# Keeping a bf16 copy of thirteen weight units in device memory for three later slots of a decoder trunk

### Which function is being tuned?

```python
def _layer(x, ...):
    h = _rmsnorm(x, norm_mix_pre[l])
    proj = h @ w_in[l]                      # x_r | q | k | v | g_A | g_B
    A = rg_lru(causal_conv4(x_r))
    B = band_attention(q, k, v)             # window 128
    m = (sigmoid(g_A) * (A @ w_lru_o[l]) + sigmoid(g_B) * (B @ w_attn_o[l])) @ w_out[l]
    x = x + _rmsnorm(m, norm_mix_post[l])
    u = causal_conv3(_rmsnorm(x, norm_ffn_pre[l]) @ w_up[l])
    return x + _rmsnorm((gelu(u_gate) * u_val) @ w_down[l], norm_ffn_post[l])
```

### Which lines change?

While slot 0 runs, the units numbered 10 to 22 in order of first use are written from their ring slots to a new bf16 tensor `wkeep` in device memory. They are units of layer 0: `w_in` 6, 7, 10 to 13, 16 and 17, all four of `w_lru_o` and the first of `w_attn_o`. SyncE issues these stores: when its list reaches the first item that uses unit n, it waits until unit n+3 has landed and stores that one. The load that takes a ring slot next (unit n+7) also waits for the store out of it. In slots 1, 4 and 5 the loads of the same thirteen units, 39 in all, read `wkeep` (512 KB of bf16) and not the fp32 source (1 MB). What TensorE computes stays the same.

```diff
+AHEAD = 3
+FIRST_KEPT = 10
+LAST_KEPT = 23
...
+    wkeep = nc.dram_tensor("wkeep", [30, 128, 2048], BF16, kind="Internal").ap()
...
+    w_kept = [sg.sig("w_kept%d" % i, 16) for i in range(RING)]
...
+    kept = {u[1:]: number[u] for u in units if u[0] == 0 and FIRST_KEPT <= number[u] < LAST_KEPT}
+    first_use = {}
+    for s, item in work:
+        for u in units_of(s, item):
+            first_use.setdefault((s,) + u, (s, item))
...
                 if n >= RING:
                     pool.wait_ge(filled.at("unit", *units[n - RING]))
-                e.dma_start(out=wslots[n % RING][:], in_=src[l * per + i]).then_inc(w_in[n % RING].tick(*units[n]), 16)
+                    if units[n - RING][0] == 0 and units[n - RING][1:] in kept:
+                        pool.wait_ge(w_kept[n % RING].at(units[n - RING][1:]))
+                copied = s and (name, l, i) in kept
+                if copied:
+                    pool.wait_ge(w_kept[kept[name, l, i] % RING].at((name, l, i)))
+                e.dma_start(out=wslots[n % RING][:], in_=wkeep[kept[name, l, i]] if copied else src[l * per + i]).then_inc(w_in[n % RING].tick(*units[n]), 16)
...
         for s, item in work:
+            for u in units_of(s, item):
+                n = number[(s,) + u] + AHEAD
+                if s == 0 and first_use[(s,) + u] == (s, item):
+                    for m in range(0 if n == AHEAD else n, n + 1):
+                        if FIRST_KEPT <= m < LAST_KEPT:
+                            v = units[m]
+                            sp.wait_ge(w_here(*v))
+                            e.dma_start(out=wkeep[m], in_=wslots[m % RING][:]).then_inc(w_kept[m % RING].tick(v[1:]), 16)
             if item[0] in do:
                 do[item[0]](s, *item[1:])
-        for z in [ls_out, pl_out, kv_out, knew_out, cache_out, ys_out, pf_out] + x_st + sf_out:
+        for z in w_kept + [ls_out, pl_out, kv_out, knew_out, cache_out, ys_out, pf_out] + x_st + sf_out:
             sp.wait_ge((z.sem, z.count))
```

### Where does the old version spend its time?

How to read it: one execution, slowest core, us unless ns; L and a number is a source line. 1 busy time by engine, 2 the same in 40 slices (tenths; PEclk the granted TensorE clock), 3 DMA queues, 4 the chain that set the end, 5 groups by cost and what they waited for, 6 DMA issues and landing times.

```text
span 2622.4 us, 47457 instructions; the slowest of 8 cores (2592.0 to 2622.4 us)
## 1 busy us (share of the span) xinstructions
PE 2476.3 (94%) x14744; PEld 1224.5 (47%) x14744; DVE 1831.2 (70%) x3302; ACT 1582.1 (60%) x2717; POOL 694.0 (26%) x1256
## 2 busy tenths in 40 slices
PE   6799989999979999999999999999999999999997
PEld 3455445444435544444444444444444444445444
DVE  5757777558875577765887568884787658785891
ACT  5845458555674554765549555684567655594662
POOL 2312652123232165211322113211232113221230
PEclk9999999999989999999999999999999999999999
DMA  9899897999969778899998999899999999989898
GB/s 203 142 170 167 136 166 141 182 165 156 161 127 188 152 140 155 161 191 184 147 178 151 191 196 160 154 191 168 175 168 171 185 189 158 163 165 192 157 153 177
DMA packets 128004, 437.55 MB, mean 167 GB/s; under 512 B 15248, under 2 KB 23824, under 8 KB 127248
## 3 DMA queue, kind: packets, MB, share of 16 engines
q0 software_dynamic: 91584, 333.49, 77.2%
q1 hardware_dynamic: 35024, 100.06, 13.2%
q10 hardware_dynamic: 1152, 0.96, 0.1%
HBM read 729.46 MB, written 46.56 MB: 296 GB/s over the span
## 4 chain that ended last, share of the span: by engine, by line
PE 70%; ACT 8%; DMA 7%; issue 6%; DVE 5%; POOL 3%; DVEq 0%; ACTq 0%; SPq 0%; POOLq 0%
PE ps L676 65%; DMA wslot<-wup_r 3%; ACT Sb L1353 2%; DMA xin<-xp 2%; PE ps L692 1%; ACT L1067 1%; POOL cvs L1904 1%; DMA wslot<-wdn_r 1%; PE ps L906 1%; POOL tmps L1902 1%; PE ps L956 1%; PE ps L978 1%; DMA wslot<-win_r 1%; DVE Pn L1708 1%; PE ps L755 1%
## 5 line engine op out<-in xcount | busy, mean ns | idle before, releaser
L676 PE MATMUL ps<-h,wslot 128*128 128x512 bf16 x6224 | 1415.4, 381 | 28.3 <-DMA wslot<-wup_r 11.5
L676 PEld LDWEIGHTS ps<-h,wslot 128*128 128x128 bf16 x6224 | 597.2, 98 | 722.1 <-issue 54.1
L1554 DVE SCALAR_TENSOR_TENSOR cvr<-ps,smalls,cvr 128x512 f32<-128x512 f32 x1024 | 699.8, 744 | 139.2 <-ACT cvr L1235 137.8
L1235 ACT ACTIVATE cvr<-ps,smalls 128x512 f32<-128x512 f32 x512 | 395.6, 780 | 275.8 <-PE ps L676 272.7
L676 PE MATMUL ps<-A,wslot 128*128 128x512 bf16 (+2 forms) x2144 | 460.4, 373 | 16.9 <-DMA wslot<-wdn_r 7.4
L676 PEld LDWEIGHTS ps<-A,wslot 128*128 128x128 bf16 x2144 | 208.0, 99 | 254.3 <-issue 35.2
L1808 POOL DMA_DIRECT2D wslot<-wup_r x256 | 139.6, 548 | 551.0 <-PE ps L676 508.3
L1566 DVE TENSOR_TENSOR A<-cvr 128x1024 bf16<-128x1024 f32 x128 | 165.8, 1296 | 10.4 <-ACT cvr L1246 10.4
L1406 ACT ACTIVATE sgt<-ps 128x512 f32<-128x512 f32 x120 | 70.7, 595 | 147.2 <-PE ps L676 134.9
L1067 ACT ACT_TABLE_LOAD x112 | 143.7, 1283 | 9.1 <-issue 7.1
L1246 ACT ACTIVATE cvr<-cvr 128x1024 f32<-128x1024 f32 x128 | 134.7, 1053 | 20.9 <-POOL cvr L1872 15.7
(11 more groups left out here) (186 smaller groups left out, 2743.8 us busy)
## 6 DMA issues: line engine op xcount, KB each, us to landing
wslot<-wup_r POOLq DMA_DIRECT2D x256, 512.0 KB, 11.1
wslot<-win_r POOLq DMA_DIRECT2D x144, 512.0 KB, 12.8
wslot<-wdn_r POOLq DMA_DIRECT2D x128, 512.0 KB, 9.9
xspill<-mbuf SPq DMA_DIRECT2D x48, 512.0 KB, 8.3
xin<-xspill SPq DMA_DIRECT2D x46, 512.0 KB, 13.1
xin<-xp SPq DMA_DIRECT2D x32, 512.0 KB, 13.9
wslot<-wlo_r POOLq DMA_DIRECT2D x32, 512.0 KB, 8.8
wslot<-wao_r POOLq DMA_DIRECT2D x32, 512.0 KB, 10.7
```

Source lines behind the costliest of these rows:

```text
L676: r = e.matmul(out(t), lhs(k), rhs(k), start=(k == 0), stop=(k == nk - 1))
L1235: e.activation(out=cvr[:, r, vg, 0:TP], in_=t[:, :], func=AF.Identity, scale=taps(l, 2, jj), bias=tapb(l, jj)).then_inc(cv_ok.tick(s, j, v ...
L1554: x = e.scalar_tensor_tensor(out=o, in0=t[:, :], scalar=taps(l, k, jj), in1=o, op0=ALU.mult, op1=ALU.add)
```

### How fast was the old version?

| | value |
|---|---|
| median of 3 runs | 2620.01 us (2619.76 to 2813.05) |
| profiled execution, its own time | 2623.93 us |
| span of the profiled core (core 4) | 2622.4 us |
| spans of the 8 cores | 2592.0 to 2622.4 us |
| PE busy | 2476.3 us (94%) |
| DVE / ACT / POOL busy | 70% / 60% / 26% |
| DMA moved, mean rate | 437.55 MB, 167 GB/s |
| HBM read, written | 729.46 MB, 46.56 MB |

### Faster or slower?

Change in run time: +0.29%.

The changed kernel takes 2628.12 us (median of 7 runs) against 2621.66 us for the kernel before (median of 7). The ratio is 1.0029 with a 95% interval of 1.0017 to 1.0042, so it is slower by 4 to 11 us. The medians here are over all executions, some of which fell into a slower state of the chip with a lower clock, while the ratios, their intervals and means over cores use the undisturbed ones alone, so an effect's size is read from the ratio and not from two medians. Spans of the profiled execution run from 2604.9 to 2627.7 us.

A forecast was written before the change was run, and what follows sets the result against it. The prediction took TensorE to set the end, busy 2476.3 of 2622.4 us. From 2620 us it took 6 us for cheaper reads and added 2 us for the stores' backlog, giving 2616 us, with a range of 2605 to 2626 us.

The forecast's parts named there:

- What bounds the kernel: Whole span: TensorE sets the end, busy 2476.3 of 2622.4 us, with little of its idle time ending on a weight.
- The bytes: Thirteen stores added to slot 0, 39 cheaper copy reads in slots 1, 4 and 5; a weight load is 0.52 MB.
- The reads: Slots 1, 4 and 5: cheaper copy reads give 6 us, from ring waits and some earlier activation loads together.
- The DMA time they free: Slots 1, 4 and 5: 39 x 1.4 = 55 us of DMA time taken away, some 18 us in each.
- the third of the waits for the ring: A third of TensorE's 20.8 us of ring waits is credited as saved, part of the 6 us.
- some earlier activation loads: Activation loads landing earlier, credited with ring waits for 6 us together; no size of their own.
- The step that failed: Slot 0, about 88 to 155 us: early-issued loads absorb some 16 us of store backlog; 2 us reaches TensorE.
- strongest way to the other side: Slot 0's backlog and refills waiting for stores reach TensorE nearly whole, +14 us; freed DMA time returns nothing; 2634 us.

### Why was the prediction wrong?

The forecast was a gain of 4 us: 6 us from cheaper reads in later slots, less 2 us that the stores would cost. The measured change is a loss of 0.29%, some 8 us.

**The main cause is the DMA traffic of the thirteen stores in slot 0.** They delay one load that TensorE was about to need, the V cache of the sample group. With the stores alone the kernel was 0.64% slower (interval 0.32 to 0.96%); with the same bytes stored from a tile that nothing waits for, again 0.64% (0.44 to 0.83%), and TensorE waited 13.2 us for the V cache. That load was issued at 138.7 us, as in the kernel before, but landed after 33.6 us and not 15.0. With seven stores in place of thirteen TensorE waited 5.0 us for it, and with one store not at all.

**Point by point.** *What bounds the kernel*, TensorE at 2476 busy us with little of its idle time ended by a weight, was right. *The bytes* were right: thirteen stores write 6.8 MB more and 39 loads of the copy read 20.4 MB less.

*The reads*: forecast 6 us; with the reads and a single store the kernel took 2610.84 us against 2620.22, ratio 0.9977 (0.9966 to 0.9988), or 3 to 9 us, so this term held in size. The DMA time they free was estimated at 55 us, and that held too: on the mean of eight cores the software queue's own time was 68 and 76 us under the kernel before in two traces of the changed kernel, while in two kernels that make the stores and never read the copy it was 13 and 19 us under; some 50 to 60 us are left for the reads. One half of the reason for the 6 us did not hold, the third of the waits for the ring: core 4's 20.8 us were the longest of the eight cores, the mean was 10.4 us, and it was 8.6 us with the reads and one store, 8.2 us in the changed kernel and 6.5 us with the stores alone. That the term came out all the same is in part luck. The part of the gain that the traces place lies between the attention of slot 4 and that of slot 5, where the kernels with all 39 reads of the copy pick up some 3.5 us more than those without any. It is no weight wait at all: there the load of the next pass's activations ended the chain. SyncE's and DMA's rows for `xin` on core 4 from 1380 to 1510 us, before and changed:

```profile
L2013 SPq DMA_DIRECT2D xin<-xp x4: 333/428/695, 1447.8 to 1471.4; - x4
...
  ACT sq L1079: 10.7, 2
  PE ps L692: 3.5, 2
...
DMA to landing us min/median/max: 8.4/14.9/18.6
```

```profile
L2029 SPq DMA_DIRECT2D xin<-xp x4: 429/470/1219, 1457.3 to 1480.6; - x4
...
  ACT sq L1090: 2.2, 1
...
DMA to landing us min/median/max: 5.5/7.5/12.6
```

The four loads landed in 7.5 us instead of 14.9 (medians) and TensorE's 3.5 us of waiting behind them are gone. The other cores and kernels agree: between 1380 and 1510 us TensorE's waits for the squares of these activations are 4.0 us in the kernel before on the mean of eight cores, 2.9 and 3.0 us in the two kernels whose later loads all read fp32, and 0.7 us on every core of every kernel with all 39 reads of the copy. The forecast had credited "some earlier activation loads", and that was the better half of its reason. Where the rest of the 3 to 9 us arises is not shown.

*The step that failed* is "some 16 us of backlog must be absorbed by loads that are issued well ahead of use. I expect 2 us of it to reach TensorE." The absorption was assumed. Only ring loads were looked at, seven units deep. The V cache load beside them is issued 22 us before use, landed in 16 us and had 5 us to spare, and it stands in the same software queue. The first slot ended 16.5 us late on the mean of eight cores. This adds up as 13.5 us for the V cache, 0.9 us for the K cache (`kTs`), and about 2 us of TensorE's clock after the stall. That the backlog was put at 16 us is in part luck: it was 24 us of stores less 7.5 us of spare time, while the hardware queue's own time rose by 19 us and not 24 in the kernels with the stores alone, and the clock was no term of it. Core 4 shows the stall and the clock (its slot 0 ended 19.6 us late, as it had lost some 3 us before its first store, which went out at 91.6 us):

```profile
160.00:170.00 10.00, 4.26 (x39) 2.36 (x39) 1.11 (x2) 2.92 (x6) 1.06 (x2) 0.84 1.03 223
170.00:180.00 10.00, 2.08 (x36) 1.57 (x38) 0.00 (x0) 0.00 (x0) 1.06 (x2) 0.50 1.05 213
180.00:190.00 10.00, 9.71 (x68) 4.79 (x67) 4.40 (x7) 1.93 (x3) 0.53 (x1) 0.80 1.02 156
```

(windows of the changed kernel; the column before the last two is the granted clock). TensorE idled from 164.4 to 177.9 us; the clock went down to 0.50, which is the 1.2 GHz level, and a mean of 0.80 over the next 10 busy us costs 2 us against full clock.

The forecast's strongest way to the other side, +14 us in slot 0 with nothing given back and 2634 us at the end, had slot 0 nearly right (16.5 us) and ended 6 us above the measured time, as much as the reads were seen to give. It named refills that wait behind SyncE. In the changed kernel GpSimd did wait 12.7 us for a store and issued the V cache load 20 us late. But with those waits taken away and the thirteen stores kept, slot 0 ended 16.1 us late all the same. And with the V cache load put ahead of the waiting refill and those behind it, slot 0 still ended 11.6 us late, as the load then took 26.1 us to land. So the waits are no separate loss; what the order of the loads decides is some 5 of the 16.5 us.

The Trainium skill says the same of the engines: "DMAs initiated by the scalar, sync or gpsimd engine will ultimately run on the same 16 DMA engines and interleave with each other" (DMA: Bandwidth & Descriptors, Issuing engines are not separate DMA queues). The traces agree: with the thirteen stores on SyncE's queue and no refill waiting for them, that queue rose from 22.1 to 44.8% of the engines' time between 88 and 165 us, and GpSimd's fell from 67.9 to 52.5%.

### What carries over to other kernels?

When DMA traffic is added to a stretch whose engines are over 90% busy, list every load that lands there, not only the stream that is being changed, and for each one its issue, its landing and its first use; the one with the least slack (here 5 us) can pay for most of the backlog, as it did here. A wait that the new code introduced and that shows up right before the stall is a suspect, and not yet the cause: keep the bytes and take the wait away before blaming it. The order in which loads go out is worth a look of its own (here some 5 us). A saving that is spread over many later loads is real, but it is worth only what ends on the critical path (here 3 to 9 us of some 50 to 60 us of freed DMA time), so the bytes that pay for it belong where the engines have room.

### What was not expected of the hardware?

- Loads on one queue slowed down as another queue was filled. Issued between 137.9 and 139.5 us, the V cache loads on the software queue of core 4 landed in 15.0 us before, in 24.3 us with seven stores of 0.52 MB on the hardware queue, and in 33.6 us with thirteen. Issued later beside thirteen stores they took less: 26.1 us when issued at 142.5 us with the refills behind them held back, and 17.0 us when issued at 158.6 us.
- A load from the bf16 copy landed in 7.8 us (median of 39), the fp32 loads of `w_in` in 10.7 us in the same kernel and 12.8 us before. Loads that were not changed landed sooner too, those of `w_up` in 9.6 us and not 11.1 on the same core, but this is in part the session: on the mean of eight cores they went from 10.5 to 9.9 us, and with the stores alone to 10.1.
- The stores themselves took 21.0 us to land in slot 0 (median of thirteen, core 4); with a single store in the kernel it took 5.9 us.
